# The first tap of a gated convolution moved from VectorE to ScalarE, and the sums read in the PSUM banks

## The chip, the cores and the metric

One core of a Trainium2 chip runs the whole program as one launch. The metric is the device time of that core in microseconds: the median of 3 runs of the kernel before is 3890.64 us (3890.63 to 3891.31).

## The reference, cut to what matters

Two small networks run one after the other on 256 tokens of width 1024, all in float32: an mLSTM layer, block attention and two mixture-of-experts layers (16 experts), then four layers that each have a mixer, a cross-attention and a gated convolutional feed-forward. The change touches the last of these alone, in all four layers (2F = 5632 channels, a causal depthwise convolution of width 3):

```python
def causal_shift(x, k):
    return jnp.pad(x, ((0, 0), (k, 0), (0, 0)))[:, : x.shape[1]]

def conv_glu_ffn(h, w_up, conv_w, conv_b, w_down):
    u = h @ w_up
    u = sum(conv_w[CONV_WIDTH_2 - 1 - k] * causal_shift(u, k) for k in range(CONV_WIDTH_2)) + conv_b
    val, gate = jnp.split(u, 2, axis=-1)
    return (jax.nn.silu(gate) * val) @ w_down
```

So a channel's value at token t is w2 u[t] + w1 u[t-1] + w0 u[t-2] + b: the last tap (w2) meets the token itself, the two earlier taps meet the tokens before it.

## The kernel before, in words

**Weights in units.** Every weight matrix comes in units of 1 MB (128 x 2048 float32), loaded by SyncE's queue into a ring of five slots. Matmuls run in a rounded format, so a unit is split in two: ScalarE casts the high part out of the ring (line 1282, `high_part`), then another engine subtracts to get the low part, and TensorE does three matmuls (high x high, high x low, low x high; lines 482 to 484) for each tile. The split units are counted by m, and their parts rotate through three buffers. VectorE makes the low part where m % 3 is 0 or 1 (line 1782), GpSimd where it is 2 (line 1074). `high_ahead` and `low_ahead` decide how far ahead of TensorE an engine works: up to two split units past the unit that it is at, and a part's buffer is written only when TensorE has taken the unit three before.

**The feed-forward** (`ffn`, once for each engine) has 11 steps of 256 hidden channels in each layer. In step s TensorE takes unit g(s) (gate columns) and u(s) (value columns), each 2 x 8 x 3 matmuls of 256 columns into one PSUM bank (`to_channels`; banks 4 to 7 in turn), and, from s = 2 on, d(s - 2) (down rows), 4 x 2 x 3 matmuls of 512 columns summed in banks 0 to 3. Channels lie on the partitions, two groups of 128 side by side, the 256 tokens along the free axis. The last two down units follow the last step.

**The gate and the value.** In the kernel before ScalarE copies a finished bank into U (line 1294), an SBUF tile with two columns of zeros ahead of the 256 tokens, so that the shifted taps need no special case. VectorE's `conv` then does the last tap with the bias as a tensor_scalar (line 1802, two halves), and the two earlier taps as four scalar_tensor_tensors (line 1807), all in SBUF. The weights and biases are columns of COL, one number per partition.

**The order** is written out by hand, and each engine executes its own list in that order:

- ScalarE (`up`, lines 1706 to 1725): casts due before g(s); copy of the gate's bank; wait for VectorE's gate convolution; SiLU; casts due before u(s); copy of the value's bank; wait for VectorE's product; split (high part of the hidden values). Then the casts due before d(s - 2).
- VectorE (`up`, lines 2486 to 2497): low parts due; gate convolution; low parts due; value convolution; wait for SiLU; product (line 1795); wait for the split; low part of the hidden values (line 1807).
- A bank is used again when the engine that `frees` names has passed a given instruction; TensorE waits for it in `bank`.

The three units of a step and the three part buffers keep in phase, so in a given layer GpSimd always gets the same kind of unit: gate units in layers 1 and 3, value units in layer 2, down units in layer 0.

Of the kernel before, what the change touches and what calls it, by code (L numbers as in the profile page):

```python
# [16 lines left out]
ALU = mybir.AluOpType  # L17
ACT = mybir.ActivationFunctionType
# [3 lines left out]
T = 256  # L22
# [147 lines left out]
def build(nc, A, out, old):  # L170
    new = Book()
    ctx = ExitStack()
    with ctx:
# [50 lines left out]
        def bank2(b):  # L224
            return banks[b][:, :].rearrange("p (a t) -> p a t", a=2)
# [11 lines left out]
        def bank_of(*key):  # L237
            return 4 if old is None else old.bank[key]
# [111 lines left out]
        def ffn_tiles():  # L350
            v, a = Views(), Arena()
            v.HT, v.xn = a.take2(KD, T), a.take(TT, D)
            v.hids = [a.take2(4, T) for _ in range(3)]
            v.raw = [a.take(2, T) for _ in range(2)]
            v.U = [a.take(2, 2 + T) for _ in range(4)]
            v.CV = [a.take(2, T) for _ in range(2)]
            return v

# [78 lines left out]
        def _(eng):  # L437
# [55 lines left out]
            def to_channels(w, src, nk, n_out, counter, *key):  # L493

                for n in range(0, n_out, 2):
                    b = next_bank(*key, n)
                    for j in range(2):
                        for k in range(nk):
                            last = mm(bank2(b)[:, j, :], w[:, k, (n + j) * P:(n + j + 1) * P], src[:, k, :],
                                      k == 0, k == nk - 1)  # L500
                    last.then_inc(sums.sem, sums.up(*key, n))
                    frees(b, counter, *key, n)
                taken()
# [501 lines left out]
            def ffn(layer):  # L1005
                channels(FN.xn, vector, "ffn", layer)
                pe.wait_ge(vector.sem, vector.at("ffn", layer, "h"))
                w_up, w_dn = A["ffn_w_up_2"][layer], A["ffn_w_down_2"][layer]

                def up(s):  # L1010
                    w = take(("ffn_g", layer, s), cols_of(w_up, FF + s * 256, 256))
                    to_channels(w, FN.HT, KD, 2, scalar, "ffn_g", layer, s)
                    w = take(("ffn_u", layer, s), cols_of(w_up, s * 256, 256))
                    to_channels(w, FN.HT, KD, 2, scalar, "ffn_u", layer, s)

                def down(s):
                    w = take(("ffn_d", layer, s), rows_of(w_dn, 2 * s, 2))
                    pe.wait_ge(vector.sem, vector.at("ffn_hid", layer, s))
                    to_tokens(w, FN.hids[(s // 2) % 3], 2, s == 0, s == KF // 2 - 1, 2 * (s % 2), "ffn_y", layer)
                    sums.named("ffn_down", layer, s)  # L1020

                for s in range(KF // 2):
                    up(s)
                    if s >= 2:
                        down(s - 2)
                sums.named("ffn_last_up", layer)
                down(KF // 2 - 2)
                down(KF // 2 - 1)
                for b in range(4):
                    frees(b, vector, "add", "ffn", layer, b)  # L1030
                sums.named("end", "ffn", layer)
# [217 lines left out]
        def _(eng):  # L1249
# [42 lines left out]
            def copy(o, i, *name):  # L1292
                order()
                eng.copy(o, i).then_inc(scalar.sem, scalar.up(*name))  # L1294
# [406 lines left out]
            def ffn(layer):  # L1701
                fence("xa", layer)
                rms_rows("ffn", layer, after=("add", "xa", layer, 3))
                normed_split(FN.HT, "ffn", layer)

                def up(s):
                    i, turn = s % 2, (s // 2) % 3
                    high_ahead(("ffn_g", layer, s))
                    sc.wait_ge(sums.sem, sums.at("ffn_g", layer, s, 0))
                    if s >= 2:  # L1710
                        sc.wait_ge(vector.sem, vector.at("ffn_conv_g", layer, s - 2))
                    else:
                        sc.wait_ge(vector.sem, vector.at("ffn_pad", layer))
                    copy(FN.U[2 * i + 1][:, :, 2:2 + T], bank2(bank_of("ffn_g", layer, s, 0)), "ffn_g", layer, s, 0)
                    sc.wait_ge(vector.sem, vector.at("ffn_conv_g", layer, s))
                    act(FN.CV[i], FN.CV[i], ACT.Silu, "ffn_silu", layer, s)
                    high_ahead(("ffn_u", layer, s))
                    sc.wait_ge(sums.sem, sums.at("ffn_u", layer, s, 0))
                    if s >= 2:
                        sc.wait_ge(vector.sem, vector.at("ffn_conv_u", layer, s - 2))  # L1720
                    copy(FN.U[2 * i][:, :, 2:2 + T], bank2(bank_of("ffn_u", layer, s, 0)), "ffn_u", layer, s, 0)
                    sc.wait_ge(vector.sem, vector.at("ffn_product", layer, s))
                    if s >= 6:
                        sc.wait_ge(sums.sem, sums.at("ffn_down", layer, 2 * (s // 2) - 5))
                    split_high(FN.hids[turn][:, 2 * i:2 * i + 2, :], FN.raw[i], "ffn_high", layer, s)

                for s in range(KF // 2):
                    up(s)
                    if s >= 2:
                        high_ahead(("ffn_d", layer, s - 2))  # L1730
                if (layer + 1) % 3 == 0 and layer + 1 < DEPTH2:
                    sc.wait_ge(sums.sem, sums.at("ffn_last_up", layer))
                    memory_parts(layer + 1)
                high_ahead(("ffn_d", layer, KF // 2 - 2))
                high_ahead(("ffn_d", layer, KF // 2 - 1))
                before_add()
                scalar.named("end", "ffn", layer)
# [19 lines left out]
        def _(eng):  # L1757
# [709 lines left out]
            def ffn(layer):  # L2467
                fence("xa", layer)
                rms(X, FN.xn, ("ffn", layer), "ffn", layer)
                normed_split(FN.HT, "ffn", layer)  # L2470
                for u in FN.U:
                    memset(u[:, :, 0:2], 0.0, *(("ffn_pad", layer) if u is FN.U[-1] else ()))

                def conv(dst, u, c0, *name):
                    w = lambda j, n: col("ffn_conv_w_2", (layer * 3 + j) * 2 * KF + c0 + n)
                    lag[0] = 1
                    for n in range(2):
                        ts(dst[:, n, :], u[:, n, 2:2 + T], w(2, n), col("ffn_conv_b_2", layer * 2 * KF + c0 + n),
                           ALU.mult, ALU.add)
                    for j in (1, 0):  # L2480
                        for n in range(2):
                            stt(dst[:, n, :], u[:, n, j:j + T], w(j, n), dst[:, n, :], ALU.mult, ALU.add,
                                *(name if j == 0 and n else ()))
                    lag[0] = 0

                def up(s):
                    i, turn = s % 2, (s // 2) % 3
                    low_ahead(("ffn_g", layer, s))
                    ve.wait_ge(scalar.sem, scalar.at("ffn_g", layer, s, 0))
                    conv(FN.CV[i], FN.U[2 * i + 1], KF + 2 * s, "ffn_conv_g", layer, s)  # L2490
                    low_ahead(("ffn_u", layer, s))
                    ve.wait_ge(scalar.sem, scalar.at("ffn_u", layer, s, 0))
                    conv(FN.raw[i], FN.U[2 * i], 2 * s, "ffn_conv_u", layer, s)
                    ve.wait_ge(scalar.sem, scalar.at("ffn_silu", layer, s))
                    tt(FN.raw[i], FN.raw[i], FN.CV[i], ALU.mult, "ffn_product", layer, s)
                    ve.wait_ge(scalar.sem, scalar.at("ffn_high", layer, s))
                    split_low(FN.hids[turn][:, 2 * i:2 * i + 2, :], FN.raw[i], 1.0, "ffn_hid", layer, s)

                for s in range(KF // 2):
                    up(s)  # L2500
                    if s >= 2:
                        low_ahead(("ffn_d", layer, s - 2))
                if (layer + 1) % 3 == 0 and layer + 1 < DEPTH2:
                    ve.wait_ge(sums.sem, sums.at("ffn_last_up", layer))
                    memory_parts(layer + 1)
                low_ahead(("ffn_d", layer, KF // 2 - 2))
                low_ahead(("ffn_d", layer, KF // 2 - 1))
                add_acc(("ffn_y", layer), "ffn", layer)
                vector.named("end", "ffn", layer)
# [73 lines left out]
```

## Time and profile before

| what | us |
|---|---|
| median of 3 runs | 3890.64 |
| the profiled execution, by its own time | 3891.42 |
| its span, first to last instruction | 3889.6 |
| TensorE busy | 3337.7 (86%) |
| VectorE busy | 1956.3 (50%) |
| ScalarE busy | 1298.0 (33%) |
| GpSimd busy | 769.6 (20%) |

The busy times are sums over the span. They overlap, so they don't say what sets the end; the chain of waits does, which is followed back from the last instruction through whatever released it. In the rows further down PE is TensorE, DVE is VectorE, ACT is ScalarE, POOL is GpSimd, and "L1802" is line 1802 of the kernel. "ARENA" is the SBUF area that holds U, the convolutions' results and the hidden values, "ARENA_R" the same area in the rounded format, "COL" the columns, "ring" and "parts" the weights, "bank" PSUM. "x2" says that a row holds two instructions.

### The profile page before, as it was taken

To read this page: it belongs to the slowest core of one execution; us is meant where nothing else is said; L and a number is where in the kernel's file an instruction comes from. 1 tells how busy PE (TensorE), PEld (TensorE's weight loads), DVE (VectorE), ACT (ScalarE), POOL (GpSimd) and SP (SyncE) were. 2 spreads that over 40 slices of the span, in tenths; PEclk is the share of its full clock that TensorE was granted. 3 is DMA by queue.
4 is the path that set the end of the run, shared out by engine and by line. 5 is a ranking of instruction groups with operands and counts; after the bars stand their busy time and mean duration, and the time that the engine had idled before them with its cause. 6 is when DMAs were issued, how large, how long until landed. Compare 5 with 4: busy or idle time off the path is not lost.

```text
span 3889.6 us, 47790 instructions
## 1 busy us (share of the span) xinstructions
PE 3337.7 (86%) x20372; PEld 2921.6 (75%) x20372; DVE 1956.3 (50%) x2620; ACT 1298.0 (33%) x1419; POOL 769.6 (20%) x311
## 2 busy tenths in 40 slices
PE   8898899999977699999968988798955778897887
PEld 6667499999966598999957878687843367886776
DVE  2232343333353543444554773536769934664476
ACT  0111133333422234443434344543420024343443
POOL 0000012222210112222211221011215411222122
PEclk9999899999988899999989998899977899998999
DMA  8443546565542445555533453143420233454342
GB/s 286 134 141 119 184 143 216 184 205 194 185 152 98 160 148 167 177 182 190 179 114 124 155 176 130 60 139 127 163 103 22 65 125 114 159 171 132 112 152 103
DMA packets 423093, 572.85 MB, mean 147 GB/s; under 512 B 9024, under 2 KB 363344, under 8 KB 422752
## 3 DMA queue, kind: packets, MB, share of 16 engines
q1 hardware_dynamic: 416928, 547.39, 42.6%
q0 software_dynamic: 5952, 22.39, 1.6%
q8 instruction: 161, 2.64, 0.3%
q14 instruction: 52, 0.43, 0.0%
HBM read 568.70 MB, written 1.05 MB: 146 GB/s over the span
## 4 chain that ended last, share of the span: by engine, by line
PE 62%; DVE 24%; ACT 7%; issue 5%; DMA 2%; POOL 1%; DVEq 0%; ACTq 0%; POOLq 0%
PE bank L482 14%; PE bank L483 14%; PE bank L484 14%; PE bank L485 13%; DVE ARENA L1795 5%; DVE ARENA L1807 4%; DVE ARENA L1802 4%; PE bank L535 4%; DVE parts L1782 4%; ACT parts L1282 3%; PE bank L490 2%; ACT ARENA L1290 1%; DVE X L1807 1%; DVE ARENA_R L1807 1%; ACT ARENA_R L1290 1%
## 5 line engine op out<-in xcount | busy, mean ns | idle before, releaser
L482 PE MATMUL bank<-ARENA_R,parts 128*128 128x256 f32 x4160 | 1191.7, 286 | 112.8 <-DVE parts L1782 39.2
L1074 POOL TENSOR_TENSOR parts<-ring,parts 128x2048 fp32r<-128x2048 f32 x137 | 636.1, 4643 | 2776.0 <-ACT parts L1282 2776.0
L483 PE MATMUL bank<-ARENA_R,parts 128*128 128x256 f32 x4160 | 1180.6, 284 | 0.0
L484 PE MATMUL bank<-ARENA_R,parts 128*128 128x256 f32 x4160 | 1179.8, 284 | 0.0
L1782 DVE TENSOR_TENSOR parts<-ring,parts 128x2048 fp32r<-128x2048 f32 x275 | 674.2, 2457 | 854.0 <-ACT parts L1282 854.0
L1282 ACT CAST parts<-ring 128x2048 fp32r<-128x2048 f32 x412 | 778.8, 1900 | 360.5 <-PE bank L484 327.6
L482 PEld LDWEIGHTS bank<-ARENA_R,parts 128*128 128x128 f32 x4160 | 797.0, 192 | 134.5 <-DVE parts L1782 46.1
L483 PEld LDWEIGHTS bank<-ARENA_R,parts 128*128 128x128 f32 x4160 | 797.1, 192 | 1.8
L484 PEld LDWEIGHTS bank<-ARENA_R,parts 128*128 128x128 f32 x4160 | 796.5, 191 | 0.0
L482 PE MATMUL bank<-parts,ARENA_R 128*128 128x512 f32 x1216 | 486.7, 400 | 26.5 <-DVE ARENA_R L1807 11.2
L483 PE MATMUL bank<-parts,ARENA_R 128*128 128x512 f32 x1216 | 482.3, 397 | 0.0
L484 PE MATMUL bank<-parts,ARENA_R 128*128 128x512 f32 x1216 | 481.7, 396 | 0.0
L482 PEld LDWEIGHTS bank<-parts,ARENA_R 128*128 128x128 f32 x1216 | 229.4, 189 | 85.5 <-DVE parts L1782 12.7
L485 PE MATMUL bank<-ARENA 128*32 128x256 f32 (+6 forms) x876 | 183.7, 423 | 122.7 <-DVE ARENA L1795 78.7
L1290 ACT ACTIVATE ARENA_R<-ARENA 128x512 fp32r<-128x512 f32 x124 | 78.4, 632 | 605.5 <-DVE ARENA L1795 605.5
L484 PEld LDWEIGHTS bank<-parts,ARENA_R 128*128 128x128 f32 x1216 | 229.3, 189 | 56.4
L483 PEld LDWEIGHTS bank<-parts,ARENA_R 128*128 128x128 f32 x1216 | 229.4, 189 | 52.7
L1795 DVE TENSOR_TENSOR ARENA<-ARENA 128x512 f32<-128x512 f32 (+9 forms) x367 | 253.9, 706 | 21.7 <-POOL ARENA L1184 4.9
L485 PEld LDWEIGHTS bank<-ARENA 128*128 128x128 f32 (+3 forms) x876 | 117.0, 182 | 183.1 <-DVE ARENA L1795 85.8
L1802 DVE TENSOR_SCALAR ARENA<-ARENA,COL 128x256 f32<-128x256 f32 x192 | 192.3, 1039 | 118.5 <-ACT ARENA L1294 118.2
L535 PE MATMUL bank<-ring,CSIL 128*128 128x256 f32 x896 | 210.3, 395 | 14.6 <-ACT CSIL L1290 13.4
L1290 ACT ACTIVATE ARENA<-ARENA 128x512 f32<-128x512 f32 (+7 forms) x163 | 79.1, 497 | 395.6 <-DVE ARENA L1807 240.7
(144 smaller groups left out, 2632.4 us busy)
## 6 DMA issues: line engine op xcount, KB each, us to landing
ring<-in_ffn_w_up SPq DMA_DIRECT2D x88, 1024.0 KB, 5.2
ring<-in_moe_w_gate SPq DMA_DIRECT2D x64, 1024.0 KB, 5.5
ring<-in_moe_w_up SPq DMA_DIRECT2D x64, 1024.0 KB, 5.4
ring<-in_moe_w_down SPq DMA_DIRECT2D x64, 1024.0 KB, 5.1
ring<-in_w_ada SPq DMA_DIRECT2D x56, 1024.0 KB, 5.3
ring<-in_ffn_w_down SPq DMA_DIRECT2D x44, 1024.0 KB, 5.0
ring<-in_xa_wkv SPq DMA_DIRECT2D x32, 1024.0 KB, 5.4
ring<-in_a_w_in SPq DMA_DIRECT2D x16, 1024.0 KB, 5.5
```

The source lines that it names most:

```text
L482: eng.matmul(o, l.hi, r.hi, start=start, stop=False)
L483: eng.matmul(o, l.hi, r.lo, start=False, stop=False)
L484: return eng.matmul(o, l.lo, r.hi, start=False, stop=stop)
L485: return eng.matmul(o, l, r, start=start, stop=stop)
L535: last = eng.matmul(banks[b][:, 0:256], CSIL[:, k:k + 1].broadcast_to([P, P]), w[:, k, :], start=k == 0, stop=k == KD - 1)
L1074: eng.tensor_tensor(p[:, 1, 0:size], w, p[:, 0, 0:size].bitcast(F32), ALU.subtract) \
L1282: eng.copy(p[:, 0, 0:size], w).then_inc(hi.sem, 1)
L1290: eng.activation(o, i, f, bias=bias, scale=scale, accum_out=acc).then_inc(scalar.sem, scalar.up(*name))
L1782: eng.tensor_tensor(p[:, 1, 0:size], w, p[:, 0, 0:size].bitcast(F32), ALU.subtract) \
L1795: eng.tensor_tensor(o, a, b, op).then_inc(vector.sem, vector.up(*name))
L1802: eng.tensor_scalar(o, a, s1, s2, op0, op1).then_inc(vector.sem, vector.up(*name))
L1807: eng.scalar_tensor_tensor(o, a, s, b, op0, op1).then_inc(vector.sem, vector.up(*name))
```

## The change

U goes, with its zero columns and the memsets for them. ScalarE no longer copies a bank: it writes the last tap with the bias straight out of the bank into the convolution's destination, as two activations (Identity, with a column as scale and a column as bias). VectorE then adds the two earlier taps in place, reading the bank, each on the tokens that have such a predecessor (255 and 254 of 256). The bank is freed by VectorE's last tap, not by ScalarE. ScalarE's waits for the tile of two steps before move to the instructions that now read it last.

```diff
@@ ffn_tiles
-            v.U = [a.take(2, 2 + T) for _ in range(4)]
@@ TensorE, ffn
-                    to_channels(w, FN.HT, KD, 2, scalar, "ffn_g", layer, s)
+                    to_channels(w, FN.HT, KD, 2, vector, "ffn_g", layer, s)
...
-                    to_channels(w, FN.HT, KD, 2, scalar, "ffn_u", layer, s)
+                    to_channels(w, FN.HT, KD, 2, vector, "ffn_u", layer, s)
@@ ScalarE, ffn
+                def last_tap(dst, c0, *name):
+                    for n in range(2):
+                        act(dst[:, n, :], bank2(bank_of(*name))[:, n, :], ACT.Identity, *(name if n else ()),
+                            bias=col("ffn_conv_b_2", layer * 2 * KF + c0 + n),
+                            scale=col("ffn_conv_w_2", (layer * 3 + 2) * 2 * KF + c0 + n))
...
                     if s >= 2:
-                        sc.wait_ge(vector.sem, vector.at("ffn_conv_g", layer, s - 2))
-                    else:
-                        sc.wait_ge(vector.sem, vector.at("ffn_pad", layer))
-                    copy(FN.U[2 * i + 1][:, :, 2:2 + T], bank2(bank_of("ffn_g", layer, s, 0)), "ffn_g", layer, s, 0)
-                    sc.wait_ge(vector.sem, vector.at("ffn_conv_g", layer, s))
+                        sc.wait_ge(vector.sem, vector.at("ffn_product", layer, s - 2))
+                    last_tap(FN.CV[i], KF + 2 * s, "ffn_g", layer, s, 0)
+                    sc.wait_ge(vector.sem, vector.at("ffn_g", layer, s, 0))
...
                     if s >= 2:
-                        sc.wait_ge(vector.sem, vector.at("ffn_conv_u", layer, s - 2))
-                    copy(FN.U[2 * i][:, :, 2:2 + T], bank2(bank_of("ffn_u", layer, s, 0)), "ffn_u", layer, s, 0)
+                        sc.wait_ge(vector.sem, vector.at("ffn_hid", layer, s - 2))
+                    last_tap(FN.raw[i], 2 * s, "ffn_u", layer, s, 0)
@@ VectorE, ffn
-                for u in FN.U:
-                    memset(u[:, :, 0:2], 0.0, *(("ffn_pad", layer) if u is FN.U[-1] else ()))
-                def conv(dst, u, c0, *name):
...
-                    for n in range(2):
-                        ts(dst[:, n, :], u[:, n, 2:2 + T], w(2, n), col("ffn_conv_b_2", layer * 2 * KF + c0 + n),
-                           ALU.mult, ALU.add)
-                    for j in (1, 0):
-                        for n in range(2):
-                            stt(dst[:, n, :], u[:, n, j:j + T], w(j, n), dst[:, n, :], ALU.mult, ALU.add,
...
+                def earlier_taps(dst, c0, *name):
+                    ve.wait_ge(scalar.sem, scalar.at(*name))
+                    w = lambda j, n: col("ffn_conv_w_2", (layer * 3 + j) * 2 * KF + c0 + n)
+                    order()
+                    lag[0] = 1
+                    for back in (1, 2):
+                        for n in range(2):
+                            d = dst[:, n, back:T]
+                            stt(d, bank2(bank_of(*name))[:, n, 0:T - back], w(2 - back, n), d, ALU.mult, ALU.add,
+                                *(name if back == 2 and n else ()))
+                    lag[0] = 0
```

## Rows read from the trace of the kernel before

**Rows 1.** The page, the chain that ended last: shares of the span by engine.

```profile
PE 62%; DVE 24%; ACT 7%; issue 5%; DMA 2%; POOL 1%; DVEq 0%; ACTq 0%; POOLq 0%
```

**Rows 2.** The chain in order of time, layer 3: start us, us, what.

```profile
3761.18 4.63 DVE ARENA L1802 x2
3765.81 1.59 DVE ARENA L1807 x4
...
3767.42 0.70 DVE ARENA L1795
...
3768.68 1.90 ACT parts L1282
...
3770.61 4.49 DVE parts L1782 x2
3775.11 0.65 DVE ARENA L1802 x2
...
3777.38 0.63 ACT ARENA L1290
...
3779.71 0.58 ACT ARENA L1294
...
3780.32 4.65 DVE ARENA L1802 x2
```

**Rows 3.** Timeline of GpSimd, layer 3: start us, us, instruction [idle before].

```profile
3760.74 4.60 POOL L1074 TENSOR_TENSOR parts<-ring,parts 128x2048 fp32r<-128x2048 f32 x1 [14.55 <-ACT parts L1282]
```

**Rows 4.** Timeline of GpSimd, second expert layer, one expert.

```profile
1693.49 4.61 POOL L1074 TENSOR_TENSOR parts<-ring,parts 128x2048 fp32r<-128x2048 f32 x1 [11.16 <-ACT parts L1282]
...
1727.83 4.61 POOL L1074 TENSOR_TENSOR parts<-ring,parts 128x2048 fp32r<-128x2048 f32 x1 [11.16 <-ACT parts L1282]
```

**Rows 5.** Timeline of VectorE at the first of these.

```profile
1696.66 0.69 DVE L1795 TENSOR_TENSOR ARENA<-bank,ARENA 128x512 f32<-128x512 f32 x1 [7.50 <-PE bank L484]
1697.39 1.26 DVE L1795 TENSOR_TENSOR ARENA<-ARENA 128x512 f32<-128x512 f32 x1
```

**Rows 6.** Timelines of GpSimd and VectorE, the mixer of layer 2.

```profile
2954.81 1.14 POOL L1184 TENSOR_TENSOR parts<-ARENA 128x128 f32<-128x128 f32 x2
...
2955.25 0.48 DVE L1807 SCALAR_TENSOR_TENSOR SHARED<-ARENA,COL,bank 128x256 f32<-128x256 f32 x1
```

**Rows 7.** TensorE's waits, 3650 to 3889 us: us in total, times, longest us.

```profile
PE bank L482 <- DVE parts L1782: 17.5, 11, 1.8
```

**Rows 8.** Line 1807 by operands: count, ns minimum/median/maximum, first and last start us.

```profile
L1807 DVE SCALAR_TENSOR_TENSOR ARENA<-ARENA,COL x400: 468/477/487, 57.7 to 3862.7; 128x256 f32<-128x256 f32 x134
...
L1807 DVE SCALAR_TENSOR_TENSOR ARENA<-bank,COL,ARENA x16: 483/484/485, 212.3 to 331.8; 128x256 f32<-128x256 f32 x16
```

**Rows 9.** ScalarE's groups by shape: count, busy us, mean ns, idle before.

```profile
L1290 ACT ACTIVATE ARENA_R<-bank 128x256 fp32r<-128x256 f32 x16 | 6.1, 383 | 13.8 <-PE bank L581 13.3
...
L1290 ACT ACTIVATE parts<-SHARED,COL 128x256 f32<-128x256 f32 x8 | 4.1, 507 | 0.3
...
L1290 ACT ACTIVATE SHARED<-SHARED 128x256 f32<-128x256 f32 x8 | 3.3, 416 | 100.7 <-DVE SHARED L1807 100.7
```

**Rows 10.** Timeline of VectorE, layer 0.

```profile
2203.76 4.92 DVE L1802 TENSOR_SCALAR ARENA<-ARENA,COL 128x256 f32<-128x256 f32 x2
...
2214.98 0.73 DVE L1802 TENSOR_SCALAR ARENA<-ARENA,COL 128x256 f32<-128x256 f32 x2
...
2234.03 0.73 DVE L1802 TENSOR_SCALAR ARENA<-ARENA,COL 128x256 f32<-128x256 f32 x2
```

**Rows 11.** Timelines of GpSimd and VectorE, layer 2.

```profile
3386.11 4.60 POOL L1074 TENSOR_TENSOR parts<-ring,parts 128x2048 fp32r<-128x2048 f32 x1 [14.67 <-ACT parts L1282]
...
3387.88 4.98 DVE L1782 TENSOR_TENSOR parts<-ring,parts 128x2048 fp32r<-128x2048 f32 x1 [2.91 <-ACT parts L1282]
...
3407.14 4.96 DVE L1782 TENSOR_TENSOR parts<-ring,parts 128x2048 fp32r<-128x2048 f32 x1 [2.91 <-ACT parts L1282]
```

**Rows 12.** TensorE's waits, 3270 to 3520 us (layer 2).

```profile
PE bank L482 <- POOL parts L1074: 16.0, 9, 4.1
```

More of the change, by code:

```diff
@@ L2470, in ffn @@
                 normed_split(FN.HT, "ffn", layer)
-                for u in FN.U:
-                    memset(u[:, :, 0:2], 0.0, *(("ffn_pad", layer) if u is FN.U[-1] else ()))
-                def conv(dst, u, c0, *name):
+                def earlier_taps(dst, c0, *name):
+                    ve.wait_ge(scalar.sem, scalar.at(*name))
                     w = lambda j, n: col("ffn_conv_w_2", (layer * 3 + j) * 2 * KF + c0 + n)
+                    order()
                     lag[0] = 1
-                    for n in range(2):
-                        ts(dst[:, n, :], u[:, n, 2:2 + T], w(2, n), col("ffn_conv_b_2", layer * 2 * KF + c0 + n),
-                           ALU.mult, ALU.add)
-                    for j in (1, 0):
+                    for back in (1, 2):
                         for n in range(2):
-                            stt(dst[:, n, :], u[:, n, j:j + T], w(j, n), dst[:, n, :], ALU.mult, ALU.add,
-                                *(name if j == 0 and n else ()))
+                            d = dst[:, n, back:T]
+                            stt(d, bank2(bank_of(*name))[:, n, 0:T - back], w(2 - back, n), d, ALU.mult, ALU.add,
+                                *(name if back == 2 and n else ()))
                     lag[0] = 0
@@ L2488, in up @@
                     low_ahead(("ffn_g", layer, s))
-                    ve.wait_ge(scalar.sem, scalar.at("ffn_g", layer, s, 0))
-                    conv(FN.CV[i], FN.U[2 * i + 1], KF + 2 * s, "ffn_conv_g", layer, s)
+                    earlier_taps(FN.CV[i], KF + 2 * s, "ffn_g", layer, s, 0)
                     low_ahead(("ffn_u", layer, s))
-                    ve.wait_ge(scalar.sem, scalar.at("ffn_u", layer, s, 0))
-                    conv(FN.raw[i], FN.U[2 * i], 2 * s, "ffn_conv_u", layer, s)
+                    earlier_taps(FN.raw[i], 2 * s, "ffn_u", layer, s, 0)
                     ve.wait_ge(scalar.sem, scalar.at("ffn_silu", layer, s))
```

## The prediction

> **What bounds the kernel now.** I read the page's chain first: TensorE carries 62% of it, VectorE 24% [rows 1]. So most stages run at TensorE's pace, and a VectorE edit pays only where VectorE is on the chain. I then asked for the chain in order of time inside a gated feed-forward layer, because the edit touches nothing else. One step of layer 3 (a step is one gate unit, one value unit and one down unit of 256 channels) is a closed loop over VectorE and ScalarE, with no TensorE in it: scalar multiplies, the other taps, the product, ScalarE's split, a weight cast, two low parts, the next convolution, SiLU, a cast, the copy out of the bank, and again. It repeats after 3780.32 - 3761.18 = 19.14 us [rows 2].
>
> The odd piece in it is the pair of tensor_scalars at L1802: 4.63 us at one convolution and 0.65 us at the other, with the same shape [rows 2]. The cause stands on GpSimd's timeline: it subtracts a weight unit's low part from 3760.74 for 4.60 us, to 3765.34 [rows 3], and the pair ends 0.47 us after that. VectorE is held until GpSimd is done.
>
> Which VectorE operations are held? In the second expert layer GpSimd runs from 1693.49 to 1698.10 [rows 4]. A tensor_tensor of one bank and one SBUF tensor starts inside that and takes its usual 0.69 us; the next, of two SBUF tensors, starts at 1697.39 and takes 1.26 us, so it ends 0.55 us after GpSimd [rows 5]. The same pair of rows repeats in 14 other units of that layer. Nearest to the new instruction is a scalar_tensor_tensor of one SBUF tensor, a column scalar and one bank: 0.48 us, wholly inside a GpSimd run that starts at 2954.81 [rows 6]. So a bank source with one SBUF source runs beside GpSimd; two SBUF sources, or the tensor_scalar from SBUF, wait.
>
> TensorE's own need per step is the floor below that loop. In the second expert layer, where it waits for no weights, an expert of four such up units and two down units takes 1727.83 - 1693.49 = 34.34 us [rows 4]; half of it is one feed-forward step, 17.17 us, and that holds two or so small extra matmuls that the feed-forward lacks. I take 17.0. In layer 3 TensorE waits 17.5 us in sum for VectorE's low parts [rows 7].
>
> **The change, part by part.** There are 44 steps (11 in each of 4 layers), each with two convolutions.
>
> *Off VectorE:* the two tensor_scalars per convolution. Free of GpSimd they are 0.65 us on the chain, where held 4.63 [rows 2].
>
> *VectorE's other two taps* now read the bank instead of U. From SBUF four took 1.59 us on the chain [rows 2]; with a bank operand and a column scalar one takes 484 ns alone, from SBUF 477 [rows 8]. I add 0.05 per convolution. Bounds: nothing, or 4 x 0.007 = 0.03, if they pipeline as before; 4 x 0.484 = 1.94 us, 0.35 more, if they don't. The low end is nearest.
>
> *On ScalarE:* one copy of 0.58 us [rows 2] becomes two activations of half the width with a column as scale and another as bias. A half from a bank without columns is 383 ns; from SBUF a column as scale raises 416 to 507, so 91 ns per column [rows 9]. I take 383 + 2 x 91 = 565 ns each, 1.15 to 1.2 us the pair: 0.6 more per convolution. Bounds: 2 x 383 = 0.77 us (the columns cost nothing out of a bank), and 2 x (507 + 91) = 1.2 us (a half costs what it does out of SBUF). At the gate it is hidden by the low parts, which VectorE runs for 4.49 us while ScalarE already copies (the copy is not on that piece of the chain) [rows 2]; at the value convolution by GpSimd's 4.60 us in layers 1 and 3, and by the gate unit's low part in layer 2. If that cover were gone it would cost 44 x 0.6 = 26 us.
>
> *Moved waits:* a bank comes free when VectorE has its two taps, not at the copy. Four banks rotate over two units a step, so one is wanted again two steps later: over 30 us against some 3. ScalarE's wait for the product or the split of two steps before is met long ago. The SiLU still waits for VectorE, and behind it on ScalarE stand the next cast and the value's tap, as before. The 16 small memsets at the layers' starts go, which lie before a wait for a cast: nothing. No DMA and no queue entry moves.
>
> *Layers 1 and 3* (GpSimd takes the gate units). The value's two taps run beside GpSimd. The product, of two SBUF tensors, is late next: it is held to GpSimd's end. The new loop from GpSimd's start: 4.60 (GpSimd) + 0.55 (product's end) + 0.56 (to the cast) + 1.93 (cast) + 4.50 (two low parts) + 1.66 (four taps) + 0.66 (SiLU) + 1.87 (cast, to GpSimd's next start, 19.14 after 3760.74) = 16.33 us [rows 2, 3, 5]. That is under TensorE's 17.0, so TensorE sets the pace: 19.14 - 17.0 = 2.14 a step, over the 8 steady steps 17.1 us in each.
>
> *Layer 0* (GpSimd takes the down units). There the gate's pair is held, 4.92 us, and the loop is 2234.03 - 2214.98 = 19.05 us [rows 10]. Without the hold it is by the same durations: two casts 3.7, tap pair 1.2, four taps 1.66, SiLU 0.6, cast 1.9, low part 2.3, four taps 1.66, product 0.7, split 0.6 = 14.3. TensorE's pace again: 2.05 x 8 = 16.4 us.
>
> *Layer 2* (GpSimd takes the value units). Here not a convolution but VectorE's low part of the down unit is held: 4.98 us from 3387.88, while GpSimd runs from 3386.11; the loop is 3407.14 - 3387.88 = 19.26 us [rows 11]. That subtraction has two SBUF sources and stays held. Only the two pairs go: 2 x 0.65 = 1.3 a step, to 17.96, 8 x 1.3 = 10.4 us. It stays above TensorE's floor.
>
> *Starts and tails.* In each layer's first two steps four pairs of 0.65 go and one hold of some 2 us, and in its tail one held pair; against that the first taps on ScalarE have no cover. I estimate 4 us a layer, 16 in all.
>
> Sum: 2 x 17.1 + 16.4 + 10.4 + 16 = 77 us. The profiled execution took 3891.4 us (span 3889.6 and 1.8 around it), 0.8 above the median: 3891.4 - 77 = **3814 us**.
>
> A rule speaks against the edit. The Trainium skill, "ScalarE: Activation LUTs", section "Rules for kernel authors", says to give add and mul to VectorE, not ScalarE. Taken alone it makes the trade a loss or nothing; durations alone bear it out, 1.15 us on ScalarE against 0.65 on VectorE. It knows nothing of the hold.
>
> **Rivals.**
> 1. *The first tap from the bank is held too.* Then only the free parts of the pairs go: 0.47 to 0.65 per convolution, some 1.2 a step, 44 x 1.2 = 53: 3838 us. For it: every two-source SBUF operation at these lines is held. Against: the bank operations of [rows 5, 6].
> 2. *Layer 2 reaches TensorE's pace as well and the starts gain more*: 44 x 2.14 = 94: 3797 us. For it: the waits for GpSimd's parts in layer 2 sum to 16.0 us [rows 12]. Against: the low part is held whatever the taps do.
> 3. *An even trade.* The tap pair lies where the copy and the tensor_scalar lay, uncovered, and the taps are held: + 0.6 - 0.65 per convolution, 88 x 0.05 = 4 us: 3887. In this case the rule of the Trainium skill's page would hold. Against: the chain shows both covers.
> 4. *Slower: VectorE pays for the bank while TensorE writes its neighbours.* Place: the eight taps of a step. Let each cost x more. The loops of layers 1 and 3 become 16.33 + 4x while the value's taps stay under GpSimd, layer 0's 14.3 + 8x, layer 2's 17.96 + 8x. At x = 0.5, twice the present price, they are 18.3, 18.3 and 22.0: the gains of three layers pay for layer 2, and from there it decides. At x = 0.6 three layers are back at 19 and layer 2 loses 3.5 a step, 11 x 3.5 = 38: 3929 us. For it: no tap of this kind stands in a stretch where TensorE is full. Against: the 0.69 us from a bank in [rows 5], taken while TensorE was busy throughout.
>
> **How the numbers follow.** The forecast with its own spread (3803 to 3828: the floor from 16.8 to 17.2, the starts from 2 to 6 a layer) 0.70; rival 2 0.08; a part gain between the forecast and rival 1, where the product's wait and the tap pair cost more slack than I see, 0.04; rival 1 0.10; rival 3 0.04; rival 4 0.04. 0.2%, which is 7.8 us, is about what a measurement of this kernel tells from no change. Faster: 0.70 + 0.08 + 0.04 + 0.10 = 0.92; same 0.04; slower 0.04. The range runs from just above rival 2 at 3799 to rival 1 at 3838.
>
> **What would show it.** Right: no 4.6 us row on VectorE at a tap in layers 0, 1 and 3; taps from the bank at some 0.48 us beside GpSimd; the product stretched to GpSimd's end in layers 1 and 3; GpSimd's runs 17 us apart there and about 18 in layer 2, where the low part still takes 5; TensorE's waits for low parts gone but for layer 2. Wrong: a first tap of over 2 us while GpSimd runs (rival 1); ScalarE's pair over 1.5 us or on the chain before a tap (rival 3); taps over 0.8 us (rival 4); loops shorter than 16.8 us, which would mean that the floor was misread.

## The result, and the profile after

| what | before | after |
|---|---|---|
| median, us | 3890.74 (4 runs) | 3798.59 (4 runs, 3797.29 to 3800.89) |
| ratio to before, 95% interval | | 0.9763 [0.9747, 0.9778] |
| the profiled execution's span, us | 3889.6 | 3795.5 |
| VectorE busy, us | 1956.3 | 1802.9 |
| ScalarE busy, us | 1298.0 | 1350.7 |

The kernel is 92 us faster; 77 were forecast, and 3798.59 lies just under the range's low end of 3799. The mechanism is the one predicted, in all four layers. The page's chain, by engine, went from [rows 1] to this:

```profile
PE 72%; DVE 14%; ACT 5%; issue 5%; DMA 1%; POOL 1%; DVEq 0%; ACTq 0%; POOLq 0%
```

Ten points moved from VectorE to TensorE. Inside a step of layer 3 the chain in order of time, which in [rows 2] was VectorE and ScalarE alone, now has only TensorE; the answer's summary by line reads:

```profile
by line: PE bank L481 34.3%; PE bank L483 33.7%; PE bank L482 33.0%
```

Here is VectorE's timeline of that step (start us, us, instruction, [idle before]), to be read beside [rows 2]:

```profile
3696.63 1.66 DVE L1811 SCALAR_TENSOR_TENSOR ARENA<-bank,COL,ARENA 128x255 f32<-128x255 f32 x4 [4.02 <-ACT ARENA L1289]
3698.32 2.01 DVE L1799 TENSOR_TENSOR ARENA<-ARENA 128x512 f32<-128x512 f32 x1
3701.02 0.69 DVE L1811 SCALAR_TENSOR_TENSOR ARENA_R<-ARENA,ARENA_R 128x512 fp32r<-128x512 f32 x1 [0.70 <-ACT ARENA_R L1289]
3702.82 4.49 DVE L1786 TENSOR_TENSOR parts<-ring,parts 128x2048 fp32r<-128x2048 f32 x2 [1.11 <-ACT parts L1281]
```

GpSimd's timeline over the same stretch:

```profile
3695.14 4.63 POOL L1073 TENSOR_TENSOR parts<-ring,parts 128x2048 fp32r<-128x2048 f32 x1 [12.32 <-ACT parts L1281]
3712.11 4.63 POOL L1073 TENSOR_TENSOR parts<-ring,parts 128x2048 fp32r<-128x2048 f32 x1 [12.34 <-ACT parts L1281]
```

The taps from the bank run beside GpSimd in their usual 1.66 us for four. The product behind them has two SBUF sources and is held: 2.01 us instead of 0.69, to 3700.33, which is 0.56 us after GpSimd's end at 3699.77. The step is 3712.11 - 3695.14 = 16.97 us. The Trainium skill, "SBUF — State Buffer", section "SBUF: two separate sides", says that VectorE and GpSimd share a port pair under an exclusive lock, and that a VectorE operation wants it in a two-port mode or, against a GpSimd operation that reads SBUF, with two SBUF inputs. This case agrees: 1.66 us with a bank source and 2.01 us with two SBUF sources, both against the same GpSimd run.

In layer 2 the low part of the down unit is held as before, answering to [rows 11] (timelines of GpSimd, then of VectorE):

```profile
3325.97 4.60 POOL L1073 TENSOR_TENSOR parts<-ring,parts 128x2048 fp32r<-128x2048 f32 x1 [13.34 <-ACT parts L1281]
3343.91 4.60 POOL L1073 TENSOR_TENSOR parts<-ring,parts 128x2048 fp32r<-128x2048 f32 x1 [13.34 <-ACT parts L1281]
```

```profile
3327.74 4.98 DVE L1786 TENSOR_TENSOR parts<-ring,parts 128x2048 fp32r<-128x2048 f32 x1 [2.92 <-ACT parts L1281]
```

Its step is 17.94 us. TensorE's waits for GpSimd's parts in the steady part of that layer (3270 to 3430 us) are what is left:

```profile
PE bank L481 <- POOL parts L1073: 8.3, 8, 3.4
```

In layer 3 the tap on ScalarE is this row of its groups by shape:

```profile
L1289 ACT ACTIVATE ARENA<-bank,COL 128x256 f32<-128x256 f32 x44 | 24.8, 564 | 24.5 <-PE bank L483 23.7
```

**Where the time went, layer by layer.** A layer has 11 SiLUs on ScalarE's timeline, one a step. I split each layer at them: from the normalisation (the VectorE row with ROWG) to the first SiLU, two intervals of the first steps, eight intervals after that, and from the last SiLU to the next normalisation.

| us | to first SiLU | two intervals | eight intervals | tail | gain |
|---|---|---|---|---|---|
| layer 0 | 15.38 to 15.30 | 33.81 to 26.35 | 152.33 to 136.40 | 25.31 to 24.66 | 24.1 |
| layer 1 | 17.17 to 16.55 | 31.71 to 25.73 | 153.29 to 134.73 | 24.57 to 23.50 | 26.2 |
| layer 2 | 15.39 to 15.29 | 31.67 to 27.48 | 153.98 to 143.61 | 33.92 to 33.24 | 15.3 |
| layer 3 | 15.38 to 15.30 | 31.70 to 25.73 | 153.22 to 134.72 | 24.42 to 23.39 | 25.6 |

The eight steady intervals gave 15.9 + 18.6 + 10.4 + 18.5 = 63.4 us, the rest of the layers 27.9, and the stages between the layers 2.8, which is no more than those stages differ between kernels that don't touch them: the stage between layers 0 and 1 took 307.4 to 313.4 us in the ten profiles of this document.

### The profile page after: what moved, and what is told of

The parts are those of the page before. It is cut to its first block, busy times and chain, and to the rows that moved or that the text cites. A ratio compares the mean times of both kernels' runs of the same rounds, so it can differ in the third digit from the quotient of the medians.

```text
span 3795.5 us, 47724 instructions
## 1 busy us (share of the span) xinstructions
PE 3307.0 (87%) x20372; PEld 2907.9 (77%) x20372; DVE 1802.9 (48%) x2428; ACT 1350.7 (36%) x1507; POOL 770.0 (20%) x311
## 4 chain that ended last, share of the span: by engine, by line
PE 72%; DVE 14%; ACT 5%; issue 5%; DMA 1%; POOL 1%; DVEq 0%; ACTq 0%; POOLq 0%
PE bank L481 18%; PE bank L482 18%; PE bank L483 18%; PE bank L484 14%; DVE ARENA L1799 5%; PE bank L534 4%; DVE ARENA L1811 3%; ACT parts L1281 2%; PE bank L489 2%; ACT ARENA L1289 1%; DVE X L1811 1%; DVE ARENA_R L1811 1%; DVE ARENA L1833 1%; POOL parts L1073 1%; ACT ARENA_R L1289 1%
## 5 line engine op out<-in xcount | busy, mean ns | idle before, releaser
L1799 DVE TENSOR_TENSOR ARENA<-ARENA 128x512 f32<-128x512 f32 (+9 forms) x367 | 281.9, 782 | 21.7 <-POOL ARENA L1183 4.9
L1811 DVE SCALAR_TENSOR_TENSOR ARENA<-bank,COL,ARENA 128x254 f32<-128x254 f32 (+2 forms) x368 | 153.0, 475 | 142.5 <-ACT ARENA L1289 141.3
L534 PEld LDWEIGHTS bank<-ring,CSIL 128*128 128x128 f32 x896 | 176.5, 200 | 42.6 <-issue 16.6
```

Source lines behind the costliest of these rows:

```text
L534: last = eng.matmul(banks[b][:, 0:256], CSIL[:, k:k + 1].broadcast_to([P, P]), w[:, k, :], start=k == 0, stop=k == KD - 1)
L1799: eng.tensor_tensor(o, a, b, op).then_inc(vector.sem, vector.up(*name))
L1811: eng.scalar_tensor_tensor(o, a, s, b, op0, op1).then_inc(vector.sem, vector.up(*name))
```

## The experiments

Two theories. **H**: what bounded the layers was VectorE held by GpSimd on an operation without a bank source; once nothing on the loop is held, TensorE's pace takes over. **W**: VectorE had too much to do, and the 176 tensor_scalars taken off it paid. Every ratio is to the kernel before, run on the same chip.

**e1, GpSimd out of the feed-forward.** The kernel before, untouched but for who makes the low parts; VectorE gets work added.

```diff
-                if m % 3 == 2:
+                if on_pool(m):      # m % 3 == 2, and m is no unit of a feed-forward layer
...
```

> The kernel before, but in the feed-forward layers VectorE makes every low part, GpSimd none: 44 more subtractions of 2.25 us on VectorE, 99 us of work. Theory H (VectorE was held by GpSimd): no hold is left; the loop is cast 1.93 + low parts 4.5 + gate convolution 2.29 + SiLU 0.65 + cast 1.9 + low part 2.25 + value convolution 2.27 + product 0.72 + split 0.56 = 17.05 us a step in all four layers, against 19.04 to 19.26. Time about 3810 us (3800 to 3825), no row of VectorE over 2.5 us there. Rival W (VectorE had too much work, and the 176 tensor_scalars taken off it are what paid): slower than before, by up to the 99 us: 3890 to 3990.

Measured: 3799.7 us, ratio 0.9758 [0.9742, 0.9774]: the whole gain of the change, with the old convolution and 44 subtractions more on VectorE. VectorE's timeline of a step in layer 3:

```profile
3694.43 0.73 DVE L1820 TENSOR_SCALAR ARENA<-ARENA,COL 128x256 f32<-128x256 f32 x2
3695.08 1.67 DVE L1825 SCALAR_TENSOR_TENSOR ARENA<-ARENA,COL 128x256 f32<-128x256 f32 x4
3699.24 2.29 DVE L1800 TENSOR_TENSOR parts<-ring,parts 128x2048 fp32r<-128x2048 f32 x1 [2.50 <-ACT parts L1300]
3701.45 0.73 DVE L1820 TENSOR_SCALAR ARENA<-ARENA,COL 128x256 f32<-128x256 f32 x2
```

Both pairs take 0.73 us, the third subtraction 2.29, and the eight steady intervals are 16.96 to 16.99 us in all four layers, layer 2 too. W is out: more work on VectorE, and the kernel is as fast as after the change. H put the time at 3810, at a loop of 17.05; the measured time lies just under its range, and the loop of 16.97 is TensorE's, which from 3660 to 3760 us, in layer 3, waits for nothing on its list.

**e2, the tap back on VectorE, but from the bank.**

```diff
-                    ve.wait_ge(scalar.sem, scalar.at(*name))
+                    ve.wait_ge(sums.sem, sums.at(*name))
...
+                    for n in range(2):
+                        ts(dst[:, n, :], bank2(bank_of(*name))[:, n, :], w(2, n),
+                           col("ffn_conv_b_2", layer * 2 * KF + c0 + n), ALU.mult, ALU.add)
```

> The kernel after, but the last tap is a tensor_scalar on VectorE again, reading the bank; ScalarE has no tap and no copy. Theory H (it is the source that decides: one read from the bank is not held): the pair takes 0.7 to 0.8 us also beside GpSimd; layers 0, 1 and 3 stay within 0.2 us of TensorE's 16.96 a step (loop 16.33 + 0.75 = 17.1 in layers 1 and 3), layer 2, where both pairs lie on the loop, goes back to about 19.4. Time about 3820 us (3812 to 3832). Rival W (moving the work off VectorE paid): nearly all is lost, 3880 to 3891, steps of 19 us in all layers.

Measured: 3829.16 us, ratio 0.9835 [0.982, 0.985], inside H's range. GpSimd's timeline, then VectorE's, in layer 3:

```profile
3731.66 4.62 POOL L1073 TENSOR_TENSOR parts<-ring,parts 128x2048 fp32r<-128x2048 f32 x1 [12.55 <-ACT parts L1281]
```

```profile
3731.58 0.99 DVE L1791 TENSOR_SCALAR ARENA<-bank,COL 128x256 f32<-128x256 f32 x2 [2.46 <-PE bank L483]
3732.50 1.64 DVE L1796 SCALAR_TENSOR_TENSOR ARENA<-bank,COL,ARENA 128x255 f32<-128x255 f32 x4
3734.24 2.59 DVE L1784 TENSOR_TENSOR ARENA<-ARENA 128x512 f32<-128x512 f32 x1
```

The same multiply that took 4.63 us from SBUF [rows 2] takes 0.99 from the bank beside GpSimd, though it is slower than the 0.73 that SBUF costs undisturbed. The steady steps are 16.96 in layer 0, 17.2 in layers 1 and 3 (17.1 expected) and 19.8 in layer 2 (19.4 expected): there both pairs lie on the loop, and from the bank a pair costs a quarter of a microsecond more than the estimate, so that a step is 0.5 us longer than the 19.25 of the kernel before. So reading the bank is worth most of the change where GpSimd was in the way; moving the tap to ScalarE is worth the rest, above all in layer 2.

**e3, the tap on ScalarE, but the other two from SBUF.**

```diff
                 def last_tap(dst, u, c0, *name):
+                    copy(u[:, :, 2:2 + T], bank2(bank_of(*name)))
...
-                            stt(d, bank2(bank_of(*name))[:, n, 0:T - back], w(2 - back, n), d, ALU.mult, ALU.add,
+                            stt(d, u[:, n, 2 - back:2 - back + T], w(2 - back, n), d, ALU.mult, ALU.add,
...
```

> ScalarE makes the last tap from the bank as in the kernel after, but it also copies the bank to U, and VectorE's two earlier taps read U in SBUF. Theory H: the first of the four scalar_tensor_tensors is now held, to some 0.35 us after GpSimd's end; of a step only the tensor_scalars' free time goes, 1.1 to 1.3 us: steps of about 18.0 in all four layers, a row of some 4 us on VectorE at a tap in layers 0, 1 and 3. Time about 3840 us (3830 to 3852). Rival W: the tensor_scalars are off VectorE as in the kernel after, so 3797 to 3805.

Measured: 3843.44 us, ratio 0.987 [0.9855, 0.9884]. VectorE in layer 3, with GpSimd busy from 3739.33 to 3743.94:

```profile
3740.96 4.45 DVE L1814 SCALAR_TENSOR_TENSOR ARENA<-ARENA,COL 128x256 f32<-128x256 f32 x4 [4.17 <-ACT ARENA L1290]
3745.45 0.69 DVE L1802 TENSOR_TENSOR ARENA<-ARENA 128x512 f32<-128x512 f32 x1
```

Four taps that take 1.67 us free take 4.45: the hold has moved to the first of them. The steps are 17.8 to 18.0 in all layers. The tensor_scalars are gone from VectorE as in the kernel after, yet half of the gain is missing, 45 us. The 88 copies that ScalarE makes besides, 0.57 us each, can be a small part of that at most: e8 puts twice as much on ScalarE and costs 16 to 18 us. So it is the source in the bank that frees VectorE. This kernel has what rival 1 of the prediction supposed, a first tap that is held, and its price of 3838 us was right within 6.

**e4, the change in steps 0 and 1 only.** It sizes the starts.

```diff
+                    if s < 2:
+                        last_tap(FN.CV[i], KF + 2 * s, "ffn_g", layer, s, 0)
+                    else:
+                        copy(FN.U[2 * i + 1][:, :, 2:2 + T], bank2(bank_of("ffn_g", layer, s, 0)), "ffn_g", layer, s, 0)
...
```

> The change in steps 0 and 1 of each layer alone; steps 2 to 10 as in the kernel before. Theory S (the starts were sized too small, since where the hold meets a gate convolution no product waits behind it and the whole hold goes): the intervals between SiLUs of the first two steps shrink as in the kernel after, by 7.5, 6.0, 4.2 and 6.0 us, 23.7 in sum: 3867 us (3862 to 3872). As the prediction had it (4 us a layer with the tail): 12 at most, 3879 us (3876 to 3883).

Measured: 3873.62 us, ratio 0.9949 [0.9934, 0.9963], about 20 us: between the two and in neither range, nearer to S. The two first intervals shrank by 3.6, 5.3, 3.5 and 5.3, 17.7 in sum. The 5.9 us that are missing to the 23.6 of the kernel after have a place: the second interval ends with the gate convolution of step 2, which is of the old kind here (layer 0: 14.05 + 16.21, against 14.06 + 12.29 after).

**e5 and e6, another unit for GpSimd.** The kernel after with the phase moved, so that GpSimd gets the gate units in layer 2 (e5) or in all layers (e6).

```diff
+                    if layer == 2:      # e6: every layer
+                        return (m - first) % 3 == 1
                 return m % 3 == 2
```

> The kernel after, but in layer 2 the phase of the units is moved by one, so that GpSimd gets the gate units there as in layers 1 and 3, and not the value units. Theory H: in layer 2 the 17.94 us a step were VectorE's low part of the down unit, two SBUF sources, held by GpSimd; with gate units GpSimd runs beside the taps, and layer 2 goes to TensorE's 16.96 with the start of layer 1 (12.3, 13.4 and 16.2 us): 8 to 9 us from the steady steps and some 2.5 from the start, 3788 us (3784 to 3793). Rival T (layer 2 is slower for another reason, its weights or what follows it): steps stay at 17.94, 3796 to 3802.

> As e5, and in layer 0 as well: GpSimd gets gate units in all four layers. Theory H: layer 0 is at TensorE's pace already (16.96) and gains only in its first steps, 14.06 + 12.29 + 17.68 against 12.29 + 13.44 + 16.23 us, 2 us: 3786 us (3781 to 3791). Rival T: as the kernel after, 3796 to 3802.

Measured: e5 3792.17 us, ratio 0.9741 [0.9727, 0.9756]; e6 3792.9 us, ratio 0.9743 [0.9728, 0.9757]. In both layer 2 goes from 17.94 to 16.96 a step and its first two intervals from 27.48 to 25.73, as H says, and TensorE's list of waits is empty there. T is out: layer 2 was slow through the held low part alone. Of e6's extra 2 us in layer 0 the time shows nothing: its intervals are as expected (12.29, 13.43, 16.22), but the stretch to the first SiLU is 16.84 against 15.30, which gives the gain back. That stretch is 15.3 us or some 1.5 longer in one kernel or another, also in layers that the edit leaves alone (15.30 in layer 3 of the kernel after, 16.70 in e5). TensorE's granted clock goes with it: its mean over the stretch is 0.71 here and 0.82 in the kernel after (more in the last section).

**e7, the kernel after with GpSimd out**, as e1.

> The kernel after with all low parts of the feed-forward layers on VectorE, as e1 is for the kernel before. Theory H: e1 was already at TensorE's pace (16.97 us) in all layers, so the tap on ScalarE has nothing left to give in the steady steps; only the starts shrink, by the 0.65 us of each pair, from 14.77 to some 13.4 us an interval: e1's 3799.7 less 4 x 3 = 3788 us (3784 to 3795). Rival W (work taken off VectorE pays by itself): e1 less a further 44 x 1.3 = 57 us, 3743 us.

Measured: 3778.0 us, ratio 0.9705 [0.969, 0.9719]; its interval lies below that of the kernel after, so this version beats both kernels. The steady steps stay at 16.96, so W's further 57 us are not there. But it beats H's 3784 to 3795 as well: against e1 the first four intervals of a layer went from 14.77 + 14.76 + 16.96 + 16.98 to 13.45 + 13.44 + 15.63 + 16.40 in layer 0, 4.6 us, and much the same in each, where I had counted 3. What the first two steps gain is a lead that the next two still draw on.

**e8, ScalarE's taps twice over.**

```diff
-                    for n in range(2):
+                    for n in (0, 1, 0, 1):
```

> The kernel after with ScalarE's tap pair done twice over, 88 x 1.16 = 102 us more on ScalarE. Theory C (the pair is covered, at the gate by VectorE's low parts and at the value by GpSimd or the gate unit's low part, and what is not covered meets the slack to TensorE's pace): steady steps stay within 0.2 us of 16.96 and 17.94; only the first convolutions of a layer show it, 1.2 to 2.4 us a layer: 3806 us (3800 to 3813). Rival U (the taps lie on the chain): 44 to 88 x 1.16 more, 3850 to 3900.

Measured: 3816.93 us, ratio 0.9804 [0.9787, 0.982]: 102 us more on ScalarE cost 16 to 18, a little over C's range. In layers 0 and 2 the steps stay (16.96 and 17.99); in layers 1 and 3 they become 17.25, 0.3 more, where the longer gate pair lies between TensorE's sum and the next unit; and the stretch to a layer's first SiLU, where nothing covers the pair, grows by 1.2, 1.7, 4.0 and 3.1 us. Not all of that is the pair: in layers 2 and 3 TensorE's mean granted clock over that stretch was 0.67 and 0.71, against 0.82 in the kernel after. U is out: the pair is covered in the steady steps, with little to spare in layers 1 and 3.

## Why the prediction was right in kind and short in size

Step by step, as the prediction put them:

- **TensorE's floor**, 17.0 us a step out of the expert layer: 16.96 measured, in layers 0, 1 and 3.
- **Layer 2**, 17.96, its low part still held: 17.94, with 4.98 us for the low part, and e5 shows that the hold is the cause.
- **The product is late next**: 2.01 us, ending 0.56 us after GpSimd (0.55 from [rows 5]). It costs nothing, since that loop stays under TensorE's pace.
- **The new operations**: 565 ns a tap on ScalarE, measured 564; four taps on VectorE 1.66, measured 1.65. The cover for ScalarE's pair is there (e8).
- **The steady steps**: 17.1 + 17.1 + 16.4 + 10.4 = 61 forecast, 63.4 measured.
- **Starts and tails, 16 us: this is the step that failed.** They gave 27.9, 7 a layer, more than the 6 at the top of the forecast's spread. The two first intervals alone gave 7.5, 6.0, 4.2 and 6.0, 23.6 in sum, the tails 3.4 and the stretches to the first SiLU 0.9. I counted one hold of "some 2 us" in each start, the size that a hold has where the product stands behind it and is held in its turn. In the starts of layers 1 and 3 the hold met a gate convolution. Here are those rows of the kernel before, layer 3, VectorE:

```profile
3679.79 4.62 DVE L1802 TENSOR_SCALAR ARENA<-ARENA,COL 128x256 f32<-128x256 f32 x2 [1.59 <-ACT ARENA L1294]
3684.33 1.66 DVE L1807 SCALAR_TENSOR_TENSOR ARENA<-ARENA,COL 128x256 f32<-128x256 f32 x4
```

and of the kernel after, GpSimd, then VectorE:

```profile
3609.63 4.61 POOL L1073 TENSOR_TENSOR parts<-ring,parts 128x2048 fp32r<-128x2048 f32 x1 [31.05 <-ACT parts L1281]
```

```profile
3610.63 1.65 DVE L1811 SCALAR_TENSOR_TENSOR ARENA<-bank,COL,ARENA 128x255 f32<-128x255 f32 x4 [2.17 <-ACT ARENA L1289]
```

After a gate convolution comes ScalarE's SiLU and a cast, nothing of VectorE with two SBUF sources, so no second hold takes part of the gain back. The pair's 4.62 us went, ScalarE's pair is some 0.6 longer than its copy was, and the value's free pair gave 0.7 more: that interval fell from 16.94 to 12.29 us, 4.65. In layer 0 both steps have a hold. In its first interval the hold met the value convolution, with the product behind it. VectorE before:

```profile
2122.70 4.27 DVE L1802 TENSOR_SCALAR ARENA<-ARENA,COL 128x256 f32<-128x256 f32 x2 [3.37 <-ACT ARENA L1294]
```

and after, where the product is held instead:

```profile
2124.44 2.00 DVE L1799 TENSOR_TENSOR ARENA<-ARENA 128x512 f32<-128x512 f32 x1
```

That interval fell by 2.9 us, from 16.97 to 14.06, of which 0.7 are the free pair of the gate; the next one, with the hold at a gate convolution, by 4.55. The product is only half of the reason. In layer 0's steady steps the hold stands at a gate convolution as well [rows 10], yet a step gained 2.1 us, because TensorE's 16.96 takes over: its list of waits is empty there in the kernel after. The first two steps of a layer have no down unit, so TensorE needs less in them, and an interval of 12.29 us is possible. e4 bears the size out, as far as it reaches: 17.7 us of intervals, and the remaining 5.9 at the gate of step 2. With 27.9 in place of 16 the sum is 77 - 16 + 27.9 = 89, 3802 us.

The other 5 us of the 94 between the two profiled executions are small: 2.4 in the steady intervals, where steps 2 and 3 of layers 1 and 3 took 16.2 and 16.7 us on the lead of the start, and 2.8 between the layers, which isn't shown to belong to the change. The range was cut at 3799, just above rival 2. Rival 2's time of 3797 was hit, but not for its first reason: layer 2 did not reach TensorE's pace. Its second reason, larger starts, should have stood as a bound of that term.

Rivals 1 and 3 fail on the same rows: no tap from a bank is held. Rival 4 fails on its price: the taps take 474 ns in the median while TensorE is full, 477 before from SBUF. ScalarE's pair is longer than VectorE's, 1.16 against 0.73 or, from the bank, 0.99 us, but e2, with the pair on VectorE, is some 30 us slower than the kernel after, because ScalarE's pair is under cover and VectorE's lies on the loop. The Trainium skill's rule to leave add and mul to VectorE ("ScalarE: Activation LUTs", section "Rules for kernel authors") does not hold here.

## What to carry to other kernels

When an instruction takes several times its usual duration, look at what the other engines do at that moment before pricing its removal: e1 gained as much as the change by removing the cause and leaving the instruction. Of a hold that is lifted, ask at each place which operation comes next, whether it is held in turn, and whose pace takes over once the hold is gone; a held pair of 4.3 to 4.9 us was worth 2.2 with a held product behind it, about 4 with none, and again some 2 a step wherever TensorE's pace then set the limit. And size the first steps of a loop by their own rows, since a lead won there is spent in the steps after.

## What the runs showed that I had not expected

- Work handed to GpSimd cost more than it saved: 44 subtractions of 4.6 us there held VectorE so much that taking them back, at 2.29 us each, gained about 94 us in e1, and about 20 more on top of the change in e7.
- A tensor_scalar from a bank isn't held either, and costs 538 ns in the median, 408 from SBUF undisturbed: what it loses in speed it gains in not waiting.
- The stretch from a layer's normalisation to its first SiLU is 15.0 to 15.4 us in half of the cases and 16.4 to 17.8 in the other half, leaving e3 and e8 aside, which add work of ScalarE there. TensorE's granted clock goes with it: its mean over the stretch is 0.81 to 0.83 in every short one and 0.64 to 0.72 in every long one. In layer 0 of e6, a long one, VectorE waited 3.46 us for the normalisation's weights, TensorE was idle for 8.6 us, and the first matmuls of the gate unit then ran at 1.2 GHz, the lower of the clock's two levels; in the kernel after TensorE was idle for 6.3 us there, and the same matmuls ran at 2.4 GHz. A longer idle time doesn't always bring it: in layer 3 of the kernel before, 9.2 us of it went with 0.82. What decides stays open; it limits what a single profile says to 1 to 2.5 us a layer.
